# One DRAM tensor per core: the header (tokens, norm factors, parameters) moved to the front of each row of the weights

**Profiler page.** The page is one execution under the profiler, slowest core; times in us unless marked ns, Lnnn a source line. Parts: engine busy times, 40 slices in busy tenths (PEclk is TensorE's granted clock), DMA queues, the critical chain, the costliest instruction groups (busy, mean ns, idle before and its releaser), DMA issues.

```text
span 467.9 us, 5976 instructions; the slowest of 8 cores (463.5 to 467.9 us)
## 1 busy us (share of the span) xinstructions
PE 369.7 (79%) x2346; PEld 186.8 (40%) x2346; DVE 62.2 (13%) x199; ACT 68.4 (15%) x187; POOL 15.9 (3%) x28
## 2 busy tenths in 40 slices
PE   1997899999996699998786768665957698656684
PEld 1822335899992353333222222222312432222343
DVE  1300101110158921000000100000000310000000
ACT  2100001200175242011110100000200121010100
POOL 1000000000023400000000000000000000000000
PEclk9999999999998769999978989999798799999999
DMA  8999999999999999999999999999999999999994
GB/s 246 318 337 343 329 335 340 351 338 339 343 352 340 349 336 332 345 342 338 342 343 338 333 345 340 342 346 340 352 335 338 349 343 343 340 339 338 338 323 163
DMA packets 12771, 155.83 MB, mean 333 GB/s; under 512 B 1484, under 2 KB 2380, under 8 KB 3400
## 3 DMA queue, kind: packets, MB, share of 16 engines
q1 hardware_dynamic: 12384, 155.08, 97.2%
q10 hardware_dynamic: 360, 0.37, 0.3%
HBM read 154.86 MB, written 0.59 MB: 332 GB/s over the span
## 4 chain that ended last, share of the span: by engine, by line
DMA 98%; issue 1%; SPq 1%; ACT 0%; PE 0%; DVE 0%; ACTq 0%; DVEq 0%
DMA begin_sb<-stream 96%; DMA begin_sb<-first 2%; SPq L416 0%; PE psum L934 0%; SPq L425 0%; ACT begin_sb L663 0%; ACT x_room_sb L658 0%; PE psum L945 0%; ACT rms_sb L605 0%; DVE r_sb L1151 0%; SPq L440 0%; DVEq L1150 0%; ACTq L662 0%; ACTq L604 0%; ACTq L657 0%
## 5 line engine op out<-in xcount | busy, mean ns | idle before, releaser
L774 PE MATMUL psum<-begin_sb,norm_room_sb 128*64 128x512 f32 (+2 forms) x640 | 141.2, 586 | 40.9 <-DMA begin_sb<-stream 35.3
L774 PEld LDWEIGHTS psum<-begin_sb,norm_room_sb 128*64 128x64 f32 x640 | 48.7, 145 | 124.2 <-issue 119.3
L719 PE MATMUL psum<-begin_sb,norm_room_sb 128*32 128x512 f32 (+1 forms) x576 | 53.6, 522 | 5.9 <-DMA begin_sb<-stream 5.8
L774 PE MATMUL psum<-begin_sb,hidden_room_sb 128*64 128x512 f32 x176 | 46.2, 671 | 14.0 <-DMA begin_sb<-stream 13.9
L746 PE MATMUL psum<-hidden_room_sb,begin_sb 128*128 128x96 f32 x352 | 39.7, 275 | 0.0
L746 PEld LDWEIGHTS psum<-hidden_room_sb,begin_sb 128*128 128x128 f32 x352 | 39.5, 192 | 0.4 <-issue 0.4
L719 PEld LDWEIGHTS psum<-begin_sb,norm_room_sb 128*32 128x32 f32 x576 | 20.1, 110 | 38.0 <-issue 34.8
L774 PEld LDWEIGHTS psum<-begin_sb,hidden_room_sb 128*64 128x64 f32 x176 | 15.0, 154 | 43.9 <-issue 43.9
L934 PE MATMUL psum<-begin_sb,hidden_room_sb 128*64 128x128 f32 (+2 forms) x182 | 22.3, 377 | 7.8 <-DMA begin_sb<-stream 7.6
L1168 DVE SCALAR_TENSOR_TENSOR begin_sb<-psum,r_sb,norm_room_sb 128x512 f32<-128x512 f32 (+1 forms) x9 | 6.4, 707 | 154.8 <-PE psum L774 122.8
L694 PE MATMUL psum<-x_room_sb,begin_sb 128*128 128x96 f32 x96 | 13.1, 300 | 10.2 <-DVE x_room_sb L994 10.2
(11 more groups left out here) (113 smaller groups left out, 145.6 us busy)
## 6 DMA issues: line engine op xcount, KB each, us to landing
begin_sb<-stream SPq DMA_DIRECT2D x70, 2048.0 KB, 12.2
begin_sb<-stream SPq DMA_DIRECT2D x2, 1024.0 KB, 10.6
begin_sb<-first SPq DMA_DIRECT2D x1, 1632.0 KB, 8.5
begin_sb<-stream SPq DMA_DIRECT2D x2, 768.0 KB, 9.2
begin_sb<-stream SPq DMA_DIRECT2D x2, 512.0 KB, 8.9
begin_sb<-stream SPq DMA_DIRECT2D x2, 384.0 KB, 8.4
begin_sb<-stream SPq DMA_DIRECT2D x4, 128.0 KB, 7.2
begin_sb<-stream SPq DMA_DIRECT2D x1, 256.0 KB, 6.9
```

The costliest lines, as they stand in the source:

```text
L719: mm = pe.matmul(psum[s * GROUP:(s + 1) * GROUP, EARLY_BANK[t] + g, 0:2 * width], xn[:, k, g * GROUP:(g + 1) * GROUP], weights(c, at + 2 * ...
L774: mm = pe.matmul(psum[half_rows(h), b, 0:rhs[h].shape[-1]], lhs[h], rhs[h], start=start, stop=stop)
```

**Timings so far.**

| | before |
|---|---|
| median of 3 runs | 468.15 us (468.12 to 468.54) |
| the profiled execution, its own time | 469.55 us |
| its span, slowest core | 467.9 us (cores from 463.5 to 467.9) |
| PE busy | 369.7 us, 79% of the span |
| VectorE, ScalarE, GpSimd busy | 62.2, 68.4, 15.9 us |
| DMA | 155.83 MB, mean 333 GB/s, 12771 packets |
| queue of the weights | 97.2% of the span on 16 DMA engines |

**Computes.**

```python
# every layer: x += 0.5*SwiGLU(rms(x)); x += Mixer(rms(x)); x += 0.5*SwiGLU(rms(x))
def swiglu(h, w_in, w_out):                       # D_MODEL 1024, D_FF 2816
    gate, up = jnp.split(h @ w_in, 2, axis=-1)
    return (jax.nn.silu(gate) * up) @ w_out

def conv_heads_mixer(h, hist_a, hist_b, w_in, conv_a_w, conv_a_b, ln_a_g, ln_a_b, conv_b_w, w_out):
    z = h @ w_in                                  # 1024 x 2560
    ...                                           # 31-tap and 3-tap depthwise convolutions, gates, layer norm
    return jnp.concatenate([ya, yb], axis=-1) @ w_out, ...

def pool_mixer(h, hist, pos0, pool_w, pool_b, pool_scale):
    ...                                           # means over 2, 4, 8, 16 tokens, minus h
    mixed = jnp.einsum('btgc,gcd->btgd', pg, pool_w)
    return (mixed + pool_b) * pool_scale, ...
```

**Change tried.** The tensor `first` goes away. Each row of `stream` now holds the header and then all weights: HEADER + END columns. The header is padded to a multiple of 128 columns instead of 64, so it has 1280 columns (5120 bytes) instead of 1216, in SBUF and in DRAM. A row was 1,196,032 bytes (73 times 16 KB) and becomes 1,209,344 bytes (1181 KB, 13 KB past a multiple of 16 KB); within `stream` a packet of a full unit began at a multiple of 16 KB from the tensor's start in every partition, and now begins at other offsets, all of them multiples of 1 KB. The first load's rows were 13,056 bytes apart, back to back, and are 13,312 bytes long and 1181 KB apart now. Order, number and waits of the loads stay, and so does all that the engines compute.

```diff
-HEADER = -(-(KD * T + GAINS + PARAMS) // 64) * 64
+HEADER = -(-(KD * T + GAINS + PARAMS) // P) * P
...
             def fetch(lo, hi):
 
                 at = place(lo)
-                return sp.dma_start(w[:, at:at + hi - lo], a["stream"][:, lo - PAIR:hi - PAIR])
+                return sp.dma_start(w[:, at:at + hi - lo], a["stream"][:, HEADER + lo:HEADER + hi])
...
-            sp.dma_start(begin[:, 0:HEADER + PAIR], a["first"]).then_inc(w_landed[0], 16)
+            sp.dma_start(begin[:, 0:HEADER + PAIR], a["stream"][:, 0:HEADER + PAIR]).then_inc(w_landed[0], 16)
...
 INPUTS = {
-    "first": (P, HEADER + PAIR),
     "rows": (2 * LATE_ROWS, HALF + LATE_ROWS * P),
     "hist_c": (2, HC, HALF),
-    "stream": (P, END - PAIR),
+    "stream": (P, HEADER + END),
 }
...
-    shared = {
-        "stream": columns[:, PAIR:],
-    }
+    shared = {}
...
-            "first": np.ascontiguousarray(np.concatenate(
+            "stream": np.ascontiguousarray(np.concatenate(
                 [x_t, gains, par, history(g["state_conv_a"][0, c]), history(g["state_conv_b"][0, c]), pool_blocks,
-                 np.zeros((P, HEADER - KD * T - GAINS - PARAMS), np.float32), columns[:, 0:PAIR]], axis=1)),
+                 np.zeros((P, HEADER - KD * T - GAINS - PARAMS), np.float32), columns], axis=1)),
```

**Outcome.** Change in run time: +0.23%.

Over 22 executions of each kernel on the same chips, the median is 470.02 us after the change (469.0 to 471.53) and 468.88 us for the kernel before (468.07 to 471.16). The ratio is 1.0023, 95% interval 1.0013 to 1.0032: slower by about 1.1 us, 0.2%. The kernel issues the same 5976 instructions and moves the same 12771 packets.

The account below looks back on a forecast made before the run. The weights' DMA transfer was taken to bound the kernel: 468.15 + 0.1 us for 32 KB gave 468.3 us, or 1.8 us more if packet place costs 0.4%; forecast 468.8 us, range 464.5 to 478 us.

Parts of the forecast that it names:

- The transfer of the weights bounds the kernel: Whole kernel: last-ending chain 98% DMA, DMA engines busy 0.99 at 341 GB/s from 20 to 440 us; packet rate decides.
- 32 KB more: First load: 64 more columns in 128 partitions, costing 0.1 us at 334 GB/s.
- only the first load read packets that begin off multiples of 16 KB: Kernel before: only the first load's back-to-back rows of 13,056 bytes gave such packets; no time of its own.
- The rate in the first load: From 3 to 8 us: 334 GB/s against 341 later, 2%, explained equally well by the start's uneven slices or packet place.
- a fifth of this 2%: Whole stream, about 455 us: if packet place costs 0.4% of it, 1.8 us more.
- Slower side: Whole stream: rate falls from 341 to 326 GB/s, adding 21 us, to 489 us; slower by over 0.2% had chance 0.37.
- Faster side: Whole stream: rate rises 1%, saving 4.6 us, to 463.7 us; faster by over 0.2% had chance 0.24.
- The likeliest case: Whole kernel: time within 0.2% of the kernel before, chance 0.39.
- the chance of slower by more than that: Whole kernel: slower by over 0.2%, chance 0.37.

**Why the prediction was right, and which step was mis-sized.**

The main cause: in this kernel packets of weights that begin off multiples of 16 KB (counted from the tensor's start) move about 0.2% to 0.3% slower than packets that begin on them, all along a stream that bounds the kernel. Two kernels that differ in the offset alone, on a multiple of 16 KB and 8 KB past one, had mean spans of the eight cores 0.79 us (+-0.24) apart. With the rows of weights moved to where the change puts them and nothing else changed, the cores' spans grew by 1.00 us (+-0.27) on average; with the change kept and only the offsets put back on multiples of 16 KB, they were 0.02 us (+-0.24) below those of the kernel before. The change itself made them 1.19 us (+-0.37) longer, and the time of the kernel 1.0023 (1.0013 to 1.0032) of what it was, from 468.88 to 470.02 us.

Point by point:

- *The transfer of the weights bounds the kernel, and only its rate matters.* Right. The chain of waits was 98% DMA before and after, and the waits of SyncE for 71 landed loads grew from 407.1 to 408.3 us as a mean over the eight cores, while their mean span grew from 466.1 to 467.2 us. The slowest core's PE was busy 2.4 us longer in the profile after, and this cost nothing, as PE has 0% of the chain.
- *32 KB more cost 0.1 us.* Not contradicted. The kernel before with only its header padded took 466.59 us beside 466.68, the cores' spans 0.03 us shorter (+-0.21).
- *Before the change only the first load read packets that begin off multiples of 16 KB.* Not quite: by the kernel's own list of pieces, 10 of the 13 short ones that end the stream began off them too (after the change, all 13 do). All 70 full loads were on them before, so what the change did to the stream is as the prediction has it.
- *The rate in the first load, 334 GB/s against 341 later, may be a sign of the offset; if a fifth of this 2% is the offset, the price is 1.8 us; the forecast of 468.8 us, 0.65 us more than before, stood between that and nothing.* The direction was right and this term was mis-sized: the measured ratio is 1.1 us of 468.9, not quite double the forecast and below the 1.8 us. The fifth was a guess with no row behind it, and the row it was drawn from had no bearing on it, so that the forecast came out close is in part luck. In the same stretch of the same profile other cores, with the same back-to-back rows of the first load, read otherwise. Windows of the kernel before, cores 0, 2 and 7, columns from:to, length, granted clock, DMA share, GB/s:

```profile
core 0: us, , PEclk, DMA share, GB/s
3.00:8.00 5.00, 1.00 1.04 300
...
core 2: us, , PEclk, DMA share, GB/s
3.00:8.00 5.00, 1.00 1.08 353
...
core 7: us, , PEclk, DMA share, GB/s
3.00:8.00 5.00, 1.00 0.99 299
```

  Readings from 299 to 353 GB/s cannot show an effect of 0.2%. Over 420 us, on the other hand, the cores agree within 2 GB/s in the profiles of the two kernels that differ in the offset alone, and there the offset is visible: 343.9 GB/s as the mean of eight cores with packets on multiples of 16 KB, 342.8 with packets 8 KB past them, the layout being the same otherwise.
- *Slower side: a packet that crosses a multiple of 16 KB costs as two of 8 KB, 21 us.* It did not happen. With every packet 8 KB past a multiple the kernel took 1.0011 (1.0000 to 1.0022) of the time before. The price of 21 us was not well based either: it came from 326 GB/s in a window of 4 us on one core, and the eight cores of that profile read from 320 to 339 GB/s in the same window. What 8 KB packets would cost in a full stream was not measured.
- *Faster side: equal offsets make the 16 engines meet, and spreading lifts the rate.* It did not happen. Rows on multiples of 16 KB were the faster ones, at 1168 KB apart (the kernel before) and at 1200 KB apart alike (463.53 us of mean span against 463.55). A page of the Trainium skill, "DMA: Bandwidth & Descriptors", section "Latency and other measured facts", tells of a large loss for copies whose rows are a large power of two apart, restored by padding of 4 KiB. No row pitch here (1168, 1181 or 1200 KB) is a power of two, and no loss of that kind is to be seen, so there was nothing for the padding to restore.
- *The likeliest case was within 0.2%, the chance of slower by more than that a little lower.* The measured 0.23% lies just beyond the bound and its interval (0.13% to 0.32%) reaches across it, so the two cases can't be told apart as surely as the sign can.

Why an offset costs anything is open. By the Trainium skill, page "DMA: Bandwidth & Descriptors", section "How a descriptor splits into AXI transactions", the number of transactions depends on whether a descriptor starts at a multiple of 256 B. The weights' offsets in these layouts differ by multiples of 1 KB, so by that rule alone all of them would cost the same; the runs show differences of 0.36 to 1.19 us in the mean span, and the measurement decides. With packets that begin 1 KB past a multiple of 16 KB the cost was 0.36 us (+-0.24), at 8 KB past it 0.78 us (+-0.19). That fits neither a fixed price for each packet that crosses a multiple of 16 KB nor a price in proportion to the part behind it (0.1 us at 1 KB), but both only just, as the two were measured on different chips and their bounds are wide. No run varied the offset more finely, and the traces don't show where in memory a tensor begins, so what boundary counts is not known. Whether the distance of the rows, 1181 KB instead of a multiple of 16 KB, has a share of its own was not tried apart from the offsets: the cost was 1.00 us (+-0.27) with such rows, at many offsets, and 0.78 us (+-0.19) with rows 1200 KB apart, all at 8 KB. The difference, 0.23 us (+-0.27), doesn't show a share and doesn't rule out one of a few tenths of a microsecond.

**What to carry to other kernels.**

In a kernel that a DMA stream bounds from end to end, keep packets of 16 KB on multiples of 16 KB from the tensor's start (other sizes were not tried), also when something small is to stand in front of them: a small tensor of its own, or padding that is never read, cost nothing measurable here, and the offset cost 0.2%. A cost that acts on every packet is looked for in the mean over all cores and over a long stretch; a window of 5 us at the start of one core, or the slowest core of a few executions, doesn't show it. That two layouts differ by 0.2% is settled by a pair of kernels that differ in the offset alone, not by reading one trace.

**What was unexpected of the hardware.**

- The start of a packet within 16 KB matters at all, even at multiples of 1 KB: with packets 8 KB past a multiple of 16 KB the mean of the eight cores over 420 us was 342.8 GB/s against 343.9, and their mean span was 0.79 us (+-0.24) longer; 1 KB past one, it was 0.36 us (+-0.24) above that of the kernel before.
- Gathering the rows of the first load from places 1200 KB apart instead of back to back had no price that can be seen: the kernel with such a first load and packets on multiples of 16 KB ran at 0.9995 (0.9983 to 1.0008) of the kernel before, its mean span 0.02 us (+-0.24) shorter.
- Chips differ far more than the layouts: the kernel before took a median of 466.68 us on one and 473.17 us on another, 1.4% apart, which is why every comparison above is with executions of the kernel before on the same chip.
